# First norms' squares on VectorE and GpSimd, a new order of layer 0, and bias tables apart from the prompt's buffers

### What does this kernel compute?

```python
for l in range(DEPTH):
    sh1p, sc1p, g1p, ... = ada_mod(s_ctx, ada_w[l], ada_b[l])   # and the same for the sample
    hp = modulate(yp, norm1_g[l], sh1p, sc1p)                   # rms_norm(x, g) * (1 + scale) + shift
    hs = modulate(ys, norm1_g[l], sh1s, sc1s)
    if l % 2 == 0:
        ap, qp, kp, vp = even_proj(hp, ...)     # h @ w_in: conv channels, and q, k (normed by head), v
        att_p = dense_attn(qp, kp, vp)
        a_s, qs, k_s, vs = even_proj(hs, ...)
        att_s = na_latent(qs, k_s, vs, cache_k, cache_v, na_rpb[i])   # neighbourhood attention with a bias table
    ...
    yp = yp + g1p * mix_p
    yp = yp + g2p * sq_relu_mlp(modulate(yp, norm2_g[l], sh2p, sc2p), mlp_w1[l], mlp_w2[l])   # ys likewise
```

### What does the change do?

Four things change. The squares of the three first norms of layer 0 leave ScalarE: blocks 0 and 1 go to VectorE, block 2 to GpSimd. The planned order of layer 0 is new: all projections of the prompt, values included, come before those of sample block 1, and those before block 2; the convolutions, the modulation weights and the loads of x get new planned times. The prompt's values of layer 0 move to other memory, so that the staging buffers and the first table of the sample's bias no longer overlap prompt buffers; in layer 0 only tables after the first wait. Last, the list scheduler's priority of a step is now 0.7 of its planned time and 0.3 of a rank from the longest path behind it, in all layers.

```diff
+RANK = 0.3
+WAIT = dict(pe=0.1, act=0.1, dve=0.1, pool=0.1, sp=0.1)
...
+def urgency(book, lanes, made):
...
+    while free:
+        s = free.pop()
+        rank[s] = book.given.get(s, book.cost.get(s, 0.1)) + max([rank[u] + (0.2 if u[0] != s[0] else 0.0) for u in users.get(s, ()) if u in rank] + [0.0])
...
+    top = max(rank.values())
+    return {s: top - rank.get(s, 0.0) for s in book.planned}
...
+    prior = dict(book.planned)
+    if RANK:
+        prior = {s: (1 - RANK) * prior[s] + RANK * u for s, u in urgency(book, lanes, made).items()}
...
-                n = min(hs, key=lambda n: (max(hs[n][1], c + 0.1), hs[n][2], n))
+                n = min(hs, key=lambda n: (max(hs[n][1], c + WAIT[e]), hs[n][2], n))
...
 SPAN = dict(
-    q0=(47.0, 118.0), c0=(117.0, 160.0), c1=(162.0, 205.0), h0P=(124.0, 160.0), o0P=(178.0, 200.0), h0S=(164.0, 350.0),
+    q0=(42.0, 111.0), c0=(111.0, 134.0), c1=(136.0, 190.0), c2=(205.0, 230.0), h0P=(118.0, 150.0), o0P=(180.0, 202.0), h0S=(156.0, 345.0),
...
-    aB=((88.0, 120.0), (420.0, 560.0), (960.0, 1100.0), (1530.0, 1650.0)),
+    aB=((78.0, 124.0), (420.0, 560.0), (960.0, 1100.0), (1530.0, 1650.0)),
...
-    for G, w, k in ((GP, 0, 0), (GP, 1, 0), (GS, 0, 0), (GS, 1, 0), (GP, 2, 0), (GS, 0, 1), (GS, 1, 1), (GS, 2, 0)):
-        if w < 2:
+    for G, k in ((GP, 0), (GS, 0), (GS, 1)):
+        for w in range(2):
             st += [(("qk", G.name, 0, w, k, j), 1.95) for j in range(4)]
-        else:
-            st += [(("v", G.name, 0, vt), 1.75) for vt in range(G.nt)]
+        st += [(("v", G.name, 0, 4 * k + t), 1.75) for t in range(4)]
...
-    for key, order in (("c0", ((GP, 0), (GP, 1), (GS, 0), (GS, 1), (GP, 2), (GP, 3))), ("c1", ((GS, 2), (GS, 3)))):
+    for key, order in (("c0", [(GP, j) for j in range(4)]), ("c1", [(GS, j) for j in range(3)]), ("c2", [(GS, 3)])):
...
-        due = max(t0 - (30.0 if what[:2] == ("ada", 0) else LEAD), free[res][s] + 0.3)
+        due = max(t0 - LEAD, free[res][s] + 0.3)
...
-SZ, BZ, PZ, JZ = 19008, 13056, 4608, 14592
+SZ, BZ, PZ, JZ = 19008, 13056, 4608, 16960
...
-            lo = 6 * G.n if S else (JZ if l == 0 else BZ)
+            lo = 6 * G.n if S else (SZ + 6 * G.n if l == 0 else BZ)
...
-            lo += nv * 384
+            lo = JZ if l == 0 and not S else lo + nv * 384
...
-        X0 = {0: 14.0, 1: 46.0, 2: 62.0}
-        H0 = 41.0
+        NPOOL = ("S", 0, 1, 1)
+        squares_ring = lambda N: rSQp if N == NPOOL else (rSQf if N[1:3] == (0, 1) else rSQn)
+        X0 = {0: 10.0, 1: 46.0, 2: 65.0}
+        H0 = 38.0
...
             def norm_squares(G, l, which, k):
                 N = (G.name, l, which, k)
                 for c in range(8):
+                    if N[1:3] == (0, 1):
+                        break
...
-                            for w in after("act", *before):
+                            for w in after("act", *before, *(free_tables(l) if j else [])):
...
             def pairs(G, l, which, k):
                 N = (G.name, l, which, k)
                 for c in range(4):
+                    if N[1:3] == (0, 1) and N != NPOOL:
+                        for x in range(2):
+                            yield SQT[N][2 * c + x], 0.7
+                            s, before = rSQf.take(("nsq",) + N + (2 * c + x,), ("pair" if x else "nsum",) + N + (c,))
+                            y = yT[:, 2 * c + x, blk(G.tbs[k])]
+                            for w in after("dve", *before, ("x", G.tbs[k])):
+                                dve.wait_ge(*w)
+                            dve.tensor_tensor(out=SQn[:, s, :], in0=y, in1=y, op=ALU.mult).then_inc(*done("norm squares by DVE", "nsq", *N, 2 * c + x))
...
+            def first_squares():
+                N = NPOOL
+                for c in range(8):
+                    yield SQT[N][c], 1.27
+                    s, before = rSQp.take(("nsq",) + N + (c,), ("pair" if c % 2 else "nsum",) + N + (c // 2,))
+                    y = yT[:, c, blk(2)]
+                    for w in after("pool", *before, ("x", 2), ("nsum", "S", 0, 1, 0, 3)):
+                        pool.wait_ge(*w)
+                    pool.tensor_tensor(out=SQn[:, s, :], in0=y, in1=y, op=ALU.mult).then_inc(*done("norm squares by GpSimd", "nsq", *N, c))
...
-                    yield (-2.0, 36.0, 46.0)[tb]
+                    yield (-2.0, 33.0, 50.0)[tb]
...
-                        for w in after("sp", *before, *free_tables(l)):
+                        for w in after("sp", *before, *(free_tables(l) if l else [])):
```

More of the change, by code:

```diff
@@ L147, in later @@
     return due
+def urgency(book, lanes, made):
+    rank, order = {}, sorted(book.planned, key=lambda s: (book.planned[s], s[2]))
+    users = {}
+    for s, need in book.needs.items():
+        for x in need:
+            if book.by[x] != s:
+                users.setdefault(book.by[x], []).append(s)
+    todo = {}
+    for s in book.planned:
+        if (s[0], s[1], s[2] + 1) in book.planned:
+            users.setdefault(s, []).append((s[0], s[1], s[2] + 1))
+    left = {s: sum(1 for u in users.get(s, ()) if u in book.planned) for s in book.planned}
+    before = {}
+    for s, us in users.items():
+        for u in us:
+            if u in book.planned and s in book.planned:
+                before.setdefault(u, []).append(s)
+    free = [s for s in book.planned if left[s] == 0]
+    while free:
+        s = free.pop()
+        rank[s] = book.given.get(s, book.cost.get(s, 0.1)) + max([rank[u] + (0.2 if u[0] != s[0] else 0.0) for u in users.get(s, ()) if u in rank] + [0.0])
+        for b in before.get(s, ()):
+            left[b] -= 1
+            if left[b] == 0:
+                free.append(b)
+    top = max(rank.values())
+    return {s: top - rank.get(s, 0.0) for s in book.planned}
 def schedule(book, early, spare, after_=0.0):
@@ L173, in settle @@
         fill = n[0] == "pe" and any(x[0] in FILL for x in made.get(s, made.get(s[:2] + (s[2] + 1,), ())))
-        heads[n[0]][n] = (max([t for t, _ in times] + [soonest]), max([t + d for t, d in times] + [soonest]), book.planned[s] + (after_ if fill else 0.0))
+        heads[n[0]][n] = (max([t for t, _ in times] + [soonest]), max([t + d for t, d in times] + [soonest]), prior[s] + (after_ if fill else 0.0))
+    prior = dict(book.planned)
+    if RANK:
+        prior = {s: (1 - RANK) * prior[s] + RANK * u for s, u in urgency(book, lanes, made).items()}
     for n in lanes:
@@ L599, in program @@
         banks = rings["banks"] = Banks((placed or {}).get("banks", {}), over)
-        rSQn, rSQ, rRN, rRS, rNT, rSM = ring("SQn", 2), ring("SQ", 2), ring("RN", 1), ring("RS", 2), ring("NT", 2), ring("SM", 4)
+        rSQf, rSQp, rSQn, rSQ, rRN, rRS, rNT, rSM = ring("SQf", 2), ring("SQp", 2), ring("SQn", 2), ring("SQ", 2), ring("RN", 1), ring("RS", 2), ring("NT", 2), ring("SM", 4)
         def view(lo, shape, dt=F32):
@@ L770, in program @@
             for c in range(8):
-                sq = max(ytime(GP if N[0] == "P" else GS, *N[1:], c) + LAG["nsq"], sq + (0.7 if c % 2 else 2.9))
+                y = ytime(GP if N[0] == "P" else GS, *N[1:], c)
+                if N[1:3] == (0, 1):
+                    sq = max(y - c * 0.9 + 1.6, sq + (0.7 if c % 2 else 1.2))
+                else:
+                    sq = max(y + LAG["nsq"], sq + (0.7 if c % 2 else 1.6))
                 SQT[N].append(sq)
@@ L850, in norm_sums @@
                         pe.wait_ge(*w)
-                    mm(bank(b), ones[:], SQn[:, rSQn.of(("nsq",) + N + (2 * c,)), :], c == 0, c == 3).then_inc(
+                    mm(bank(b), ones[:], SQn[:, squares_ring(N).of(("nsq",) + N + (2 * c,)), :], c == 0, c == 3).then_inc(
                         *done("norm sums in PSUM", "nsum", *N, c))
@@ L1380, in norm_squares @@
                 for c in range(8):
+                    if N[1:3] == (0, 1):
+                        break
                     yield SQT[N][c]
                     s, before = rSQn.take(("nsq",) + N + (c,), ("pair" if c % 2 else "nsum",) + N + (c // 2,))
-                    for w in after("act", *before, ylab(G, l, which, k, c)):
+                    for w in after("act", *before, ylab(G, l, which, k, c), ("nsum", "S", 0, 1, 1, 3)):
                         act.wait_ge(*w)
@@ L1741, in pairs @@
                 for c in range(4):
+                    if N[1:3] == (0, 1) and N != NPOOL:
[6 more added lines that the diff above has]
+                            dve.tensor_tensor(out=SQn[:, s, :], in0=y, in1=y, op=ALU.mult).then_inc(*done("norm squares by DVE", "nsq", *N, 2 * c + x))
                     yield SQT[N][2 * c + 1] + 0.8, 0.45
-                    a, b = [SQn[:, rSQn.of(("nsq",) + N + (2 * c + x,)), :] for x in range(2)]
-                    for w in after("dve", ("nsq",) + N + (2 * c + 1,)):
+                    r = squares_ring(N)
+                    a, b = [SQn[:, r.of(("nsq",) + N + (2 * c + x,)), :] for x in range(2)]
+                    for w in after("dve", ("nsq",) + N + (2 * c,), ("nsq",) + N + (2 * c + 1,)):
```

(2 more changed lines are left out.)

### Where does the old version spend its time?

How to read it: one execution, slowest core, us unless ns; L and a number is a source line. 1 busy time by engine, 2 the same in 40 slices (tenths; PEclk the granted TensorE clock), 3 DMA queues, 4 the chain that set the end, 5 groups by cost and what they waited for, 6 DMA issues and landing times.

```text
span 2411.8 us, 38849 instructions; the slowest of 8 cores (2388.8 to 2411.8 us)
## 1 busy us (share of the span) xinstructions
PE 2277.3 (94%) x13050; PEld 1093.3 (45%) x13050; DVE 1184.8 (49%) x1944; ACT 1151.4 (48%) x1853; POOL 384.4 (16%) x687
## 2 busy tenths in 40 slices
PE   3798899999999999999999998999999999999999
PEld 1353344445444544454444543444554454444444
DVE  2435655554456532554446545574544663245443
ACT  3744653433427488552234645554252656863110
POOL 1210111211113301121012100121110331001000
PEclk9899899999999999999999999999999999999999
DMA  9676568986764545689575656678773536426444
GB/s 197 128 121 115 96 112 135 161 133 115 119 103 67 104 77 99 119 150 158 91 127 89 126 100 120 114 115 147 121 131 69 99 62 115 65 37 137 74 78 114
DMA packets 89166, 267.73 MB, mean 111 GB/s; under 512 B 18192, under 2 KB 23696, under 8 KB 88976
## 3 DMA queue, kind: packets, MB, share of 16 engines
q0 software_dynamic: 76544, 245.17, 60.8%
q1 hardware_dynamic: 12432, 20.09, 2.5%
HBM read 492.41 MB, written 11.67 MB: 209 GB/s over the span
## 4 chain that ended last, share of the span: by engine, by line
PE 84%; DMA 6%; ACT 3%; issue 3%; DVE 2%; POOL 0%; ACTq 0%; DVEq 0%; SPq 0%; POOLq 0%
PE psall L839 84%; DMA arena<-ada_w 2%; DMA arena<-rpbx 1%; DMA WC<-mlp_w 1%; DMA arena<-PA 1%; ACT RS L1434 1%; DVE arena L1894 1%; ACT arena L1525 0%; DMA nak_out<-arena 0%; PE psall L1206 0%; ACT arena L1423 0%; DMA WC<-odd_w_in 0%; DMA WC<-even_w_out 0%; DVE arena L1797 0%; ACT RS L1437 0%
## 5 line engine op out<-in xcount | busy, mean ns | idle before, releaser
L839 PE MATMUL psall<-arena 128*128 128x512 bf16 (+9 forms) x3960 | 803.2, 350 | 27.8 <-ACT arena L1525 7.0
L839 PE MATMUL psall<-hT,WC 128*128 128x512 bf16 x2608 | 621.8, 385 | 29.2 <-DVE yT L1783 6.1
L839 PEld LDWEIGHTS psall<-arena 128*128 128x128 bf16 (+2 forms) x3960 | 347.8, 98 | 442.9 <-issue 100.5
L1783 DVE SCALAR_TENSOR_TENSOR yT<-psall,mod,yT 128x512 f32<-128x512 f32 x480 | 359.1, 750 | 382.5 <-PE psall L839 379.4
L839 PE MATMUL psall<-hT,arena 128*128 128x512 bf16 x2072 | 475.7, 380 | 0.4 <-DVE arena L1797 0.3
L1797 DVE SCALAR_TENSOR_TENSOR arena<-psall,arena 128x512 bf16<-128x512 f32 x384 | 263.9, 690 | 385.4 <-ACT arena L1423 383.1
L1423 ACT ACTIVATE arena<-psall 128x512 bf16<-128x512 f32 x384 | 228.2, 596 | 426.9 <-PE psall L839 425.0
L839 PEld LDWEIGHTS psall<-hT,WC 128*128 128x128 bf16 x2608 | 250.8, 99 | 331.8 <-issue 56.6
L839 PE MATMUL psall<-arena,WC 128*128 128x512 bf16 x1408 | 339.8, 382 | 14.3 <-ACT arena L1475 5.7
L839 PEld LDWEIGHTS psall<-hT,arena 128*128 128x128 bf16 x2072 | 200.5, 98 | 232.2 <-issue 3.4
L1385 ACT ACTIVATE SQn<-yT 128x512 bf16<-128x512 f32 x192 | 119.7, 626 | 221.1 <-DVE yT L1783 165.2
(11 more groups left out here) (126 smaller groups left out, 1345.3 us busy)
## 6 DMA issues: line engine op xcount, KB each, us to landing
WC<-mlp_w POOLq DMA_DIRECT2D x128, 512.0 KB, 6.8
arena<-mlp_w POOLq DMA_DIRECT2D x128, 512.0 KB, 6.4
WC<-ada_w POOLq DMA_DIRECT2D x76, 512.0 KB, 8.2
WC<-even_w_in POOLq DMA_DIRECT2D x36, 512.0 KB, 9.8
arena<-ada_w POOLq DMA_DIRECT2D x20, 512.0 KB, 17.2
WC<-even_w_out POOLq DMA_DIRECT2D x16, 512.0 KB, 7.9
WC<-odd_w_in POOLq DMA_DIRECT2D x16, 512.0 KB, 9.3
WC<-odd_w_out POOLq DMA_DIRECT2D x16, 512.0 KB, 7.1
```

The source lines that it names most:

```text
L839: return pe.matmul(out, lhsT=lhsT, rhs=rhs, start=first, stop=last, skip_group_check=shared)
L1783: dve.scalar_tensor_tensor(out=yT[:, n, blk(tb)], in0=x, scalar=mod[:, l, gate + n, G.m:G.m + 1], in1=yT[:, n, blk(tb)], op0=ALU.mult, op1 ...
```

### What were the times without the change?

| what | value |
|---|---|
| median of 3 runs | 2403.66 us (2402.82 to 2404.71) |
| profiled execution, its own time | 2413.35 us |
| its span on the slowest core (core 0) | 2411.8 us |
| spans of the cores | 2388.8 to 2411.8 us |
| PE, matmuls busy | 2277.3 us, 94% |
| DVE busy | 1184.8 us, 49% |
| ACT busy | 1151.4 us, 48% |
| POOL busy | 384.4 us, 16% |
| share of the chain that ended last | PE 84%, DMA 6%, ACT 3%, issue 3%, DVE 2% |

### What was expected?

The prediction took TensorE to set the time, with gains only where it idles: 2403.7 - 11 (start) - 3 (clock) - 5 (bias tables) + 3 (blend of ranks) = 2387.7 us. It forecast 2388 us, between 2368 and 2409.

### Faster or slower?

New time over old: 0.993, so faster.

The changed kernel takes 2386.79 us (median of four runs, 2385.42 to 2388.38) against 2404.18 us for the kernel before: ratio 0.993, 95% interval 0.9916 to 0.9944, or 17.4 us less. The profiled execution took 2387.06 us. The profiled execution of before, at 2413.35 us, was 9 us above its kernel's median, so that the two traces lie further apart (26 us) than the two kernels.

What follows compares the result with a forecast made beforehand.

Steps and rivals of the forecast that it cites:

- The start: Start of layer 0 to where the sample's attention begins: 11 of 20 idle us of TensorE gained, and 3 for the clock.
- the clock: TensorE's granted clock, about 0.6 from 66 us on before the change: a gain of 3 us.
- the prompt's values: Layer 0: four value tiles of the prompt put ahead of the sample's work, some 7 us.
- the squares that leave ScalarE: Layer 0's first norms: ScalarE freed of squares, sample block two's on GpSimd; no separate size, counted within the 11 us.
- The staging buffers: Layer 0: value stores block VectorE or ScalarE, two 10 us waits; later layers lose ten; about 2412 us; slower: chance 0.18.
- The tables: Sample's bias tables: two loads of 5.45 and 13.29 us leave the chain; 5 of 7.3 idle us gained.
- The blend: Blend of ranks in the scheduler's priority: reorders all later layers without removing work, 3 us of loss.
- the four terms of the sum: Whole kernel: gains of 11 us idle time, 3 for the clock and 5 for bias tables, 3 us loss by blend.

### Why was the prediction right in its time and wrong in how it was put together?

**What the gain is.** The kernel became 17.4 us faster (2404.2 to 2386.8 us) because TensorE idles less, above all where the sample's attention of layer 0 runs: by the median of the cores 7.9 us instead of 21.3 between 202 and 345 us. Ahead of that, from 44 to 202 us, it idles 21.9 us instead of 22.4, and behind it, to 2300 us, 39.9 instead of 42.9; it is busy for 2.3 us less. No matmul was removed: TensorE runs 13050 before and after. The prediction (2388 us) had TensorE's idle time right as the thing that gives, but placed it otherwise: 14 us in the start, 5 at the sample's attention, where the bias tables had been awaited, and 3 us of loss in later layers.

**The start, counted as 11 us of idle time and 3 for the clock: there at 92 us, gone at 202.** Up to 92 us the trace has what was counted: on the slowest core TensorE is busy for 38.9 of the 48 us from 44 us on, 11.0 more than before (8.8 by the medians of the cores), the sample's projections begin 4.3 us earlier with the prompt's values (7.15 us) already done, and the granted clock in 66 to 92 us rose from 0.67 to 0.87 (median of cores). But 2.4 us of idle time came back by 131 us and 5.3 more by 202 us (medians), and by then TensorE had begun 293 thousand matmul columns, against 294 thousand before. The step stopped at 92 us and left out the stages behind it. Work that is pulled ahead can no longer fill later waits; that this is the reason is likely but not shown, nor is it shown whether the later gain needs the head start.

As the causes the prediction named first the prompt's values, some 7 us of work put ahead of the sample's, and then the squares that leave ScalarE. With the old order put back and all else kept the ratio to the kernel before was 0.9929, against 0.9930 with the new order: on top of the squares the order is worth nothing, within some 5 us. With the blend and the new tables in place, TensorE idles 22.3 us from 44 to 131 us with neither squares nor order, 15.4 with the order alone, 13.8 with the squares alone and 12.3 with both; the ratios are 0.9996, 0.9957, 0.9929 and 0.9930. So either part saves most of this idle time, and the second adds 1.5 to 3.1 us. The kernel with neither also lacks the closer planned times of the later norms' squares (1.6 us apart instead of 2.9), so that part of its distance to the others may be theirs; no run tells.

**The staging buffers, the way in which it could have become slower: it did not happen.** The prediction feared that value stores, as long as a key store, would block VectorE or ScalarE. Values now follow keys through the same two buffers, but VectorE's waits for stores fell from 7.7 us (keys) to 3.8 us (2.0 and 1.1 for keys, 0.7 for values). The key stores landed in 4.9 us instead of 9.3 (medians of four), in a stretch where the DMA share had gone from 1.02 to 0.68.

**The tables, counted as 5 us by themselves: the step that was wrong.** It took the wait for two table loads for a cost of its own, most of which other work filled. Put back alone in the changed kernel they cost nearly the whole gain, 15 us, with 16.9 us of idle time from 202 to 345 us in place of 7.9; brought alone to the kernel before they made it 0.3% slower. ScalarE's waits for table loads don't follow this: 16.0 us before, 5.6 in the changed kernel, 6.5 with the tables put back, 3.4 with the tables alone. With the tables alone the freed time at 131 to 345 us was not used (24.8 us idle against 25.6), and 6 us more were lost later. A wait that is taken away gains only what the order of the engines then makes of it.

**The blend, counted as 3 us of loss: wrong in sign and size.** Without it the changed kernel is no faster than the kernel before (1.0009), at a weight of 0.2 neither (0.9999), at 0.4 most or all of the gain is there (0.9949; 0.9935 by the six of nine times that lie together). Alone it is slower by 0.2%. So the four terms of the sum were not terms that add up: undone one by one, blend, tables, squares and order are worth 19, 15, 6.5 and 0 us, 40 together, of a gain of 17. That the sum still came out within 2 us is luck: the start's 14 us were gone at 202 us, the tables' 5 were far too small, and the blend's loss was, with the rest in place, a gain.

**What is shown and what is open.** Shown, by one traced execution of each kernel (that of the kernel before was 9 us above its median), is that the gain is less idle time of TensorE, mostly from 202 to 345 us; that squares or order shorten the first gap; and that without the tables' part, or with the rank at 0 or 0.2, TensorE idles more at 131 to 345 us (24.5, 19.0 and 23.5 us against 17.3) and behind it, in waits of a few us each. Open is why a weight of 0.3 or 0.4 gives such orders and 0.2 does not: each weight, and each undone part, makes the scheduler emit another order of all five engines, and no run held that order fixed in some layers and changed it in others. The undo runs thus measure a part together with the order that comes with it.

### What carries over to other kernels?

In a kernel whose engines run fixed, generated orders, the duration of a removed wait doesn't give the gain: every edit redraws the order, and here that moved the time by as much as the edits themselves (17 us for a weight of 0.2 in place of 0.3). Time each part alone and each part taken out before a gain is put down to it, and vary a tuning constant a little to see whether the gain hangs on it. Follow a head start to the end of the next stages: here 11 us at 92 us were gone at 202 us, and the gain came after. Summed idle time of the busiest engine, by stage and as a median over cores, went with the measured ratio: of eleven kernels the seven with 80 us or more were within 0.4% of the kernel before, and the four with under 76 us were the ones that gained.

### What did the runs show of the hardware?

The same square of a 128 x 512 tile from f32 to bf16 takes 629 ns on ScalarE, 691 on VectorE and 1036 on GpSimd (the middle of the three durations, in ns). Before:

```profile
L1385 ACT ACTIVATE SQn<-yT x24: 612/629/631, 14.3 to 83.1; 128x512 bf16<-128x512 f32 x24
```

After:

```profile
L1791 DVE TENSOR_TENSOR SQn<-yT x16: 681/691/693, 13.7 to 62.4; 128x512 bf16<-128x512 f32 x16
...
L2134 POOL TENSOR_TENSOR SQn<-yT x8: 1029/1036/1478, 76.0 to 92.3; 128x512 bf16<-128x512 f32 x8
```

GpSimd is slower than VectorE here by a factor of 1.5. The Trainium skill, "GPSIMD Engine Reference", section 3.1, gives 1.96 for an f32 add of 2048 elements per partition; this trace's factor for the square is smaller.

A store of 256 KB from SyncE landed in 9.3 us (median of four) while GpSimd's weight loads kept the DMA share at 1.02 to 1.03 (66 to 92 us), in 4.9 us in the changed kernel at 0.62 to 0.68 in the same stretch, and another of the same size in 2.0 us at a share of 0.31. Key stores of before, value stores of before with their stretch, and key stores of after:

```profile
DMA to landing us min/median/max: 5.9/9.3/10.3
...
DMA to landing us min/median/max: 2.0/2.0/2.1
...
104.00:113.00 9.00, 9.00 (x67) 6.31 (x65) 4.67 (x7) 5.89 (x10) 0.00 (x0) 1.00 0.31 117
...
DMA to landing us min/median/max: 2.0/4.9/7.5
```

The Trainium skill, "DMA: Bandwidth & Descriptors", section "Issuing engines are not separate DMA queues", says that transfers started by ScalarE, SyncE or GpSimd run on the same 16 DMA engines and interleave. These rows agree with it: SyncE's stores took longer while GpSimd's loads filled the DMA engines.
